# Half-array products of a recurrent layer: diagonal score blocks, and two column or row groups issued in turn

## The chip, the cores and the metric

The kernel runs on one core of a Trainium2 chip. Its time is the device time of one execution in microseconds (us), and the median of several executions is compared. The core's engines are called PE (TensorE, matrix products), DVE (VectorE), ACT (ScalarE), POOL (GpSimd) and SP (SyncE); PEld is PE's loading of weights.

## What is computed

One layer of a hybrid decoder on 2,048 tokens of width 1,024: a normalised and modulated input is projected, one half of the columns goes through a gated causal convolution, the other half through a gated linear recurrence with four heads of 128, the two are joined and projected out, and a mixture of 32 experts follows. The change touches the recurrence alone, which is worked out in chunks of 64 tokens:

```python
b = jnp.cumsum(lfh, axis=3)
q_dec = qh * jnp.exp(b)
k_inv = kh * jnp.exp(-b)
scores = jnp.einsum('bhncd,bhnsd->bhncs', q_dec, k_inv)
causal = jnp.tril(jnp.ones((CHUNK, CHUNK), dtype=bool))
scores = jnp.where(causal, scores, 0.0)
o_intra = jnp.einsum('bhncs,bhnse->bhnce', scores, vh)
k_end = kh * jnp.exp(b_last - b)
chunk_state = jnp.einsum('bhncd,bhnce->nbhde', k_end, vh)
def step(state, inp):
    d_state, a = inp
    return state * a[..., None] + d_state, state
o_inter = jnp.einsum('bhncd,nbhde->bhnce', q_dec, s_prev)
o = rms_norm(o_intra + o_inter, norm_gain)
```

Scores are wanted only inside a chunk of 64 tokens.

## The kernel before, in words

The mixer (`mixer_phase`) goes through the tokens in four blocks of 512 (`for t in range(NB)`). For each block PE first runs `project(t)`, the large input projection, while DVE does the convolution; then `steps(t)`, a list written out by hand per engine: FIRST for block 0, MIDDLE for blocks 1 and 2, FINAL for block 3, TAIL after them. Each engine follows its own list in order, and semaphores join them. A block has four tiles of 128 tokens, which is two chunks each. In PE's list, tile `i` has these steps:

- `("A", i)`, `scores` (L546): for each head the 128x128 products of all keys with all queries of the tile, into `pS`; DVE then copies those under the causal, chunk-wise mask into `scoreT` (`mask`, L1116). Behind it `scores` turns the decayed keys `ke` over (L551, into `pT`), for which it waits until DVE is done with the state before; ACT saves them in `scr` (L850).
- `("B", i)`, `state_sums` (L563): for the two chunks of the tile, `pD` and `pT` get keys times values; a chunk is 64 rows of the array, and the four heads of the first chunk are issued ahead of the four of the second.
- `("O", i)`, `outputs`: scores times values (L576), and then queries times state for the two chunks (L581), each 64 columns of the array, again four heads of the first chunk and then four of the second, all into `pO`.
- `("oT", i)` turns the gated outputs over (L594).

Between these steps PE's list places the output projection of tiles (`("y", w, half)`, L501), the turning of inputs (`("T", i)`, L416) and the router's steps (`("r", i)`, L511, and `("l", i)`, L518).

DVE's `next_state(t, i, 0)` (L1129 from `pD`) waits for the first chunk's sums, and `outputs` waits for that state. `next_state(t, i, 1)` (L1129 from `pT`) waits for the outputs of the tile, since it overwrites the state that they read. A product of f32 operands takes two passes on PE, each with its own weight load, so a step of four products shows as x8 in the trace, and L581 as x16.

Of the kernel before, what the change touches and what calls it, by code (L numbers as in the profile page):

```python
# [13 lines left out]
P = 128  # L14
# [5 lines left out]
NH = 4  # L20
# [4 lines left out]
NT = T // P  # L25
CH = 64
# [22 lines left out]
def wait(eng, sem, value):  # L49

    if isinstance(value, int) and value <= 0:
        return
    eng.wait_ge(sem, value)
# [26 lines left out]
def mixer_phase(nc, ap, c):  # L80

    with ExitStack() as ctx:
# [36 lines left out]
        qd, ki, ke = by_head(0), by_head(1), by_head(2)  # L119

        v = heads_buf[:, 3].rearrange("p (i n) -> p i n", i=NT)
        ob = sb("ob", [P, 2, DC])
        scr = sb("scr", [P, D])
# [8 lines left out]
        pS = ctx.enter_context(nc.psum_tensor("pS", [P, 512], F32))  # L132
        pO = ctx.enter_context(nc.psum_tensor("pO", [P, 512], F32))
        bank += [pS, pO]
        pD = ctx.enter_context(nc.psum_tensor("pD", [P, 512], F32))
        pT = ctx.enter_context(nc.psum_tensor("pT", [P, 512], F32))
# [34 lines left out]
        score_ready, masked, keT_psum, keT_ready = sem("score_ready"), sem("masked"), sem("keT_psum"), sem("keT_ready")  # L171
        dstate_ready, state_ready, o_ready, o_saved = sem("dstate_ready"), sem("state_ready"), sem("o_ready"), sem("o_saved")
# [226 lines left out]
        def _(pe):  # L399
# [135 lines left out]
            def scores(t, i):  # L535
                tok = slice(i * P, (i + 1) * P)
                if i == 0:
                    pe.wait_ge(exp_used, (t + 1) * 3 * NH)
                    pe.wait_ge(centred, (t + 1) * NCH)
                    if t == 0:  # L540
                        pe.wait_ge(mod_ready, 1)
                    wait(pe, yT_rec, t * NT)
                else:
                    pe.wait_ge(masked, t * NT + i)
                for h in range(NH):
                    last = nc.tensor.matmul(pS[:, h * P:(h + 1) * P], ki[:, h, tok], qd[:, h, tok], start=True, stop=True)  # L546
                last.then_inc(score_ready, 1)
                if i > 0:
                    pe.wait_ge(state_ready, t * 2 * NT + 2 * i)
                for h in range(NH):  # L550
                    last = nc.tensor.transpose(pT[:, h * P:(h + 1) * P], ke[:, h, tok], c.ident[:])  # L551
                last.then_inc(keT_psum, 1)

            def state_sums(t, i):
                pe.wait_ge(keT_ready, t * NT + i + 1)
                if i == 0:
                    pe.wait_ge(v_ready, (t + 1) * 4)
                if i >= 2:
                    pe.wait_ge(yT_rec, t * NT + i - 1)
                for s, out in ((0, pD), (1, pT)):  # L560
                    rows = slice(s * CH, (s + 1) * CH)
                    for h in range(NH):
                        last = nc.tensor.matmul(out[:, h * P:(h + 1) * P], scr[rows, (i % 2) * 512 + h * P:(i % 2) * 512 + (h + 1) * P],  # L563
                                                v[rows, i, h * P:(h + 1) * P], start=True, stop=True)
                    last.then_inc(dstate_ready, 1)

            def outputs(t, i):
                pe.wait_ge(masked, t * NT + i + 1)
                pe.wait_ge(state_ready, t * 2 * NT + 2 * i + 1)
                if i == 0:  # L570
                    pe.wait_ge(ln_rstd, t + 1)
                else:
                    pe.wait_ge(o_saved, t * NT + i)
                cols_of = lambda h: slice(h * P, (h + 1) * P)
                for h in range(NH):
                    nc.tensor.matmul(pO[:, cols_of(h)], c.scoreT[:, i % 2, cols_of(h)], v[:, i, cols_of(h)],  # L576
                                     start=(h == 0), stop=False, skip_group_check=True)
                for s in range(2):
                    at = i * P + s * CH
                    for h in range(NH):  # L580
                        last = nc.tensor.matmul(pO[s * CH:(s + 1) * CH, cols_of(h)], qd[:, h, at:at + CH],  # L581
                                                c.state[:, s, cols_of(h)], start=False, stop=(s == 1 and h == NH - 1),
                                                skip_group_check=True)
                last.then_inc(o_ready, 1)

            def turn_outputs(t, i):
                pe.wait_ge(o_gated, t * NT + i + 1)
# [92 lines left out]
        def _(act):  # L680
# [42 lines left out]
            def gates(t):  # L723
# [6 lines left out]
                for h in range(NH):  # L730
                    n = 8 + 2 * h
                    act.wait_ge(proj_ready, t * AU + n + 1)
                    if h == 0:
                        wait(act, o_ready, t * NT)
                        wait(act, keT_psum, t * NT)
                    A(ke[:, h], bank[n % 4][:], ACT.Sigmoid).then_inc(q_parts, 1)
                    A(qd[:, h], bank[n % 4][:], ACT.Copy).then_inc(q_parts, 1)
                    act.wait_ge(proj_ready, t * AU + n + 2)
                    A(ki[:, h], bank[(n + 1) % 4][:], ACT.Sigmoid).then_inc(q_parts, 1)
                    split_piece(t, NCH + h + 2)  # L740
# [193 lines left out]
        def _(dve):  # L934
# [177 lines left out]
                V.tensor_copy(yT[:, i % 2, 0:NH, :], cv[:, :, i * P:(i + 1) * P]).then_inc(yT_conv, 1)  # L1112

            def mask(t, i):
                dve.wait_ge(score_ready, t * NT + i + 1)
                V.copy_predicated(c.scoreT[:, i % 2].rearrange("p (h n) -> p h n", h=NH),  # L1116
                                  c.causal[:].bitcast(I32).unsqueeze(1).to_broadcast([P, NH, P]),
                                  pS[:].rearrange("p (h n) -> p h n", h=NH)).then_inc(masked, 1)

            def next_state(t, i, s):  # L1120

                m = 2 * i + s
                dve.wait_ge(dstate_ready, t * 2 * NT + m + 1)
                wait(dve, state_ready, t * 2 * NT + m)
                if s == 1:
                    dve.wait_ge(o_ready, t * NT + i + 1)
                for h in range(NH):
                    hc = slice(h * P, (h + 1) * P)
                    last = V.scalar_tensor_tensor(out=c.state[:, 1 - s, hc], in0=c.state[:, s, hc],  # L1129
                                                  scalar=decay[:, h, m:m + 1], in1=(pD, pT)[s][:, hc], op0=ALU.mult, op1=ALU.add)  # L1130
                last.then_inc(state_ready, 1)

            def save_outputs(t, i):
                dve.wait_ge(o_ready, t * NT + i + 1)
                if i >= 2:
                    dve.wait_ge(oT_psum, t * NT + i - 1)
                elif t < NB - 1:
                    dve.wait_ge(x_rstd, (t + 2) * NT)
                else:
                    dve.wait_ge(oT_psum, t * NT)  # L1140
                V.tensor_copy(ob[:, i % 2], pO[:]).then_inc(o_saved, 1)
# [1093 lines left out]
```

## Time and profile before

| | |
|---|---|
| Median of 3 runs | 1678.01 us (1675.81 to 1683.6) |
| The profiled execution's own time | 1675.42 us |
| Its span, first to last instruction | 1673.6 us |
| PE busy | 1534.5 us, 92% |
| DVE busy | 1210.7 us, 72% |
| ACT busy | 876.0 us, 52% |
| POOL busy | 369.0 us, 22% |
| Mean granted PE clock | 0.955 of full speed |

In the trace the four `steps` stretches lie at 196 to 303, 443 to 550, 690 to 794 and 934 to 1035 us; the projections stand between them; from about 1070 us on come the routing, the experts and the final sum. PE's matmuls are pipelined, so a matmul's shown duration (some 0.27 us for 128 columns) is longer than the distance between two. A PE row of the timeline joins neighbouring instructions of one line: its time runs from the first one's start to the last one's end.

### The profile page before, as it was taken

What the parts mean: (1) busy time and instruction counts of PE and PEld (TensorE: products, weight loads), DVE (VectorE), ACT (ScalarE), POOL (GpSimd) and SP (SyncE); (2) the same over time, 40 slices, a digit from 0 to 9 for tenths busy, and PEclk for the clock granted to TensorE, in tenths of its full rate; (3) what the DMA queues carried; (4) which work ended last, traced back from release to release, by engine and by line L of the source; (5) the groups of instructions that cost most, each with busy time, mean ns of one, the idle gap of its engine ahead of it and who ended that gap; (6) DMA issues with size and microseconds to landing.
All of it is one profiled execution on the core that took longest, in us unless ns stands there. A gap on an engine that the chain in (4) does not pass through costs nothing. (4 is left out here: it accounts for less than half of the span.)

```text
span 1673.6 us, 23834 instructions
## 1 busy us (share of the span) xinstructions
PE 1534.5 (92%) x7406; PEld 1121.5 (67%) x7407; DVE 1210.7 (72%) x1932; ACT 876.0 (52%) x1534; POOL 369.0 (22%) x396
## 2 busy tenths in 40 slices
PE   4799869999999999989999999848999999999974
PEld 2678754789765889765889665436677766776741
DVE  2487995497974597975597965486777888877837
ACT  3324372323463324564324353355778888877846
POOL 1000000000001000010000011114476667665640
PEclk8899989999999999999999999769999999999997
DMA  9453261323322332332322543269998998789959
GB/s 327 157 176 101 78 263 44 94 78 99 126 88 76 88 101 82 120 103 74 101 77 75 226 126 114 95 239 343 349 286 272 347 278 246 210 245 280 286 109 382
DMA packets 200421, 291.25 MB, mean 174 GB/s; under 512 B 10559, under 2 KB 158172, under 8 KB 200347
## 3 DMA queue, kind: packets, MB, share of 16 engines
q1 hardware_dynamic: 170816, 197.18, 34.5%
q0 software_dynamic: 29360, 92.99, 20.3%
q8 instruction: 45, 0.74, 0.2%
q14 instruction: 30, 0.24, 0.0%
q10 hardware_dynamic: 170, 0.10, 0.0%
HBM read 240.42 MB, written 59.26 MB: 179 GB/s over the span
## 5 line engine op out<-in xcount | busy, mean ns | idle before, releaser
L1000 DVE SCALAR_TENSOR_TENSOR cv<-late_rows,taps,cv 128x512 f32<-128x512 f32 x480 | 321.8, 747 | 0.0
L1921 DVE TENSOR_TENSOR w_rest<-wgu,w_high 128x1024 fp32r<-128x1024 f32 x192 | 234.0, 1223 | 89.7 <-ACT w_high L1844 87.8
L1844 ACT ACTIVATE w_high<-wgu 128x1024 fp32r x192 | 201.7, 1054 | 97.1 <-PE pgu L1789 74.5
L501 PE MATMUL bank<-wo,yT 128*128 128x512 f32 x512 | 224.2, 594 | 3.6 <-ACT hT L699 2.5
L472 PE MATMUL bank<-hT_high,tiles_operand 128*128 128x512 f32 x512 | 204.6, 400 | 9.6 <-DVE hT_operand L973 8.5
L473 PE MATMUL bank<-hT_operand,tiles_operand 128*128 128x512 f32 x512 | 203.9, 398 | 0.0
L474 PE MATMUL bank<-hT_high,win_operand 128*128 128x512 f32 x512 | 203.7, 398 | 0.0
L501 PEld LDWEIGHTS bank<-wo,yT 128*128 128x128 f32 x512 | 95.7, 190 | 118.3 <-issue 116.3
L1799 PE MATMUL py<-wd,hTe 128*128 x384 | 172.7, 592 | 1.8 <-DVE hTe L1944 0.9
L1787 PE MATMUL pgu<-w_high,x_high 128*128 128x512 f32 x384 | 156.7, 408 | 3.8 <-DVE x_rest L1936 3.8
L978 DVE TENSOR_TENSOR win_operand<-win,tiles_operand 128x2048 fp32r<-128x2048 f32 x48 | 109.9, 2290 | 58.1 <-ACT tiles_operand L721 58.0
L1788 PE MATMUL pgu<-w_rest,x_high 128*128 128x512 f32 x384 | 151.9, 396 | 0.0
L1789 PE MATMUL pgu<-w_high,x_rest 128*128 128x512 f32 x384 | 150.6, 392 | 0.0
L483 PE MATMUL bank<-tiles_operand,hT_operand 128*128 128x256 f32 x512 | 144.6, 283 | 0.0
L481 PE MATMUL bank<-tiles_operand,hT_high 128*128 128x256 f32 x512 | 144.6, 282 | 0.0
L482 PE MATMUL bank<-win_operand,hT_high 128*128 128x256 f32 x512 | 143.8, 281 | 0.0
L1799 PEld LDWEIGHTS py<-wd,hTe 128*128 128x128 f32 x384 | 72.4, 189 | 74.9 <-issue 71.3
L472 PEld LDWEIGHTS bank<-hT_high,tiles_operand 128*128 128x128 f32 x512 | 97.0, 189 | 34.5 <-issue 11.1
L1738 POOL DMA_INDIRECT y_dram<-yb,places x48 | 92.0, 1918 | 111.7 <-DMA y_dram<-yb,places 54.4
L474 PEld LDWEIGHTS bank<-hT_high,win_operand 128*128 128x128 f32 x512 | 97.0, 189 | 23.7
L473 PEld LDWEIGHTS bank<-hT_operand,tiles_operand 128*128 128x128 f32 x512 | 97.0, 189 | 23.3
L325 POOL DMA_DIRECT2D tiles<-x_in x16 | 8.7, 548 | 425.3 <-PE bank L483 411.8
(379 smaller groups left out, 2786.1 us busy)
## 6 DMA issues: line engine op xcount, KB each, us to landing
win<-w_in_in SPq DMA_DIRECT2D x64, 512.0 KB, 5.1
wgu<-w_gate_in SPq DMA_DIRECT2D x32, 1024.0 KB, 7.5
wgu<-w_up_in SPq DMA_DIRECT2D x32, 1024.0 KB, 12.5
wd<-w_down_in SPq DMA_DIRECT2D x32, 1024.0 KB, 12.4
win<-w_in_in SPq DMA_DIRECT2D x16, 1024.0 KB, 5.1
wo<-w_ada_in POOLq DMA_DIRECT2D x6, 2048.0 KB, 10.1
y_dram<-zeros POOLq DMA_DIRECT2D x17, 512.0 KB, 5.6
tiles<-x_in POOLq DMA_DIRECT2D x16, 512.0 KB, 6.1
```

Source lines behind the costliest of these rows:

```text
L472: nc.tensor.matmul(out[:], high[:, k, cols], hT_high[:, k, :], start=(k == 0), stop=False)
L473: nc.tensor.matmul(out[:], high[:, k, cols], hT_rest[:, k, :], start=False, stop=False)
L474: last = nc.tensor.matmul(out[:], rest[:, k, cols], hT_high[:, k, :], start=False, stop=(k == KD - 1))
L481: nc.tensor.matmul(to, hT_high[:, k, tok], high[:, k, :], start=(k == 0), stop=False)
L501: last = nc.tensor.matmul(out[:], yT[:, w % 2, k, :], wo[:, k, half * 512:(half + 1) * 512], start=(k == 0), stop=(k == KD - 1))
L1000: ins = V.scalar_tensor_tensor(out=cv[:, j], in0=u[:, j, w:w + T], scalar=tap, in1=cv[:, j], op0=ALU.mult, op1=ALU.add)
L1787: nc.tensor.matmul(pgu[s][:], x_high[:, k, :], w_high[:, k, :], start=(k == 0), stop=False)
L1788: nc.tensor.matmul(pgu[s][:], x_high[:, k, :], w_rest[:, k, :], start=False, stop=False)
L1789: last = nc.tensor.matmul(pgu[s][:], x_rest[:, k, :], w_high[:, k, :], start=False, stop=(k == KD - 1))
L1799: last = nc.tensor.matmul(py[half][:], hT[:, k, :], c.wd[:, bass.ds(slot, 1), k, half * 512:(half + 1) * 512].rearrange("p a n -> p (a n)" ...
L1844: A(w_high[:, QK * q:QK * q + QK, :], c.wgu[:, bass.ds(slot, 1), QK * q:QK * q + QK, :].rearrange("p a k n -> p (a k) n"), ACT.Copy).then_ ...
L1921: V.tensor_tensor(w_rest[:, part, :], c.wgu[:, bass.ds(slot, 1), part, :].rearrange("p a k n -> p (a k) n"), w_high[:, part, :].bitcast(F3 ...
```

## The change

`scores` computes only the two 64x64 diagonal blocks of each head, the first in the array's columns 0 to 63, the second in 64 to 127, in turn. `state_sums` and the second half of `outputs` issue the two chunks in turn, head by head, where they issued all heads of one chunk and then all of the other. The two semaphores that these steps raise are raised twice per tile, and their waits are counted anew; `next_state(t, i, 0)` now waits for the sums of both chunks.

```diff
                 for h in range(NH):
-                    last = nc.tensor.matmul(pS[:, h * P:(h + 1) * P], ki[:, h, tok], qd[:, h, tok], start=True, stop=True)
-                last.then_inc(score_ready, 1)
+                    for s in range(2):
+                        a, b = i * P + s * CH, h * P + s * CH
+                        last = nc.tensor.matmul(pS[s * CH:(s + 1) * CH, b:b + CH], ki[:, h, a:a + CH], qd[:, h, a:a + CH],
+                                                start=True, stop=True, skip_group_check=True)
+                        if h == NH - 1:
+                            last.then_inc(score_ready, 1)
...
-                for s, out in ((0, pD), (1, pT)):
-                    rows = slice(s * CH, (s + 1) * CH)
-                    for h in range(NH):
-                        last = nc.tensor.matmul(out[:, h * P:(h + 1) * P], scr[rows, (i % 2) * 512 + h * P:(i % 2) * 512 + (h + 1) * P],
-                                                v[rows, i, h * P:(h + 1) * P], start=True, stop=True)
-                    last.then_inc(dstate_ready, 1)
+                for h in range(NH):
+                    at = (i % 2) * 512 + h * P
+                    upper = nc.tensor.matmul(pD[:, h * P:(h + 1) * P], scr[0:CH, at:at + P], v[0:CH, i, h * P:(h + 1) * P],
+                                             start=True, stop=True)
+                    lower = nc.tensor.matmul(pT[:, h * P:(h + 1) * P], scr[CH:P, at:at + P], v[CH:P, i, h * P:(h + 1) * P],
+                                             start=True, stop=True)
+                upper.then_inc(dstate_ready, 1)
+                lower.then_inc(dstate_ready, 1)
...
-                for s in range(2):
-                    at = i * P + s * CH
-                    for h in range(NH):
-                        last = nc.tensor.matmul(pO[s * CH:(s + 1) * CH, cols_of(h)], qd[:, h, at:at + CH],
-                                                c.state[:, s, cols_of(h)], start=False, stop=(s == 1 and h == NH - 1),
-                                                skip_group_check=True)
-                last.then_inc(o_ready, 1)
+                at = i * P
+                for h in range(NH):
+                    left = nc.tensor.matmul(pO[0:CH, cols_of(h)], qd[:, h, at:at + CH], c.state[:, 0, cols_of(h)],
+                                            start=False, stop=h == NH - 1, skip_group_check=True)
+                    right = nc.tensor.matmul(pO[CH:P, cols_of(h)], qd[:, h, at + CH:at + P], c.state[:, 1, cols_of(h)],
+                                             start=False, stop=h == NH - 1, skip_group_check=True)
+                left.then_inc(o_ready, 1)
+                right.then_inc(o_ready, 1)
...
-                dve.wait_ge(dstate_ready, t * 2 * NT + m + 1)
+                dve.wait_ge(dstate_ready, t * 2 * NT + 2 * i + 2)
```

The order of PE's instructions for tile 0 of block 1 shows it. A row is a run of like products; `pS`, `pD`, `pT` and `pO` are the accumulators named above, `scr` holds the turned keys. Before:

```order
 L501 MATMUL bank<-wo,yT 128x512 x16
-L546 MATMUL pS<-heads_buf 128x128 x4
-L551 MATMUL pT<-ident,heads_buf 128x128 x4
-L563 MATMUL pD<-heads_buf,scr 128x128 x4
-L563 MATMUL pT<-heads_buf,scr 128x128 x4
-L576 MATMUL pO<-heads_buf,scoreT 128x128 x4
-L581 MATMUL pO<-state,heads_buf 64x128 x8
```

Here the four products of the first chunk stand ahead of the four of the second in L563, and likewise in L581. And with the change, at the same place:

```order
+L548 MATMUL pS<-heads_buf 64x64 x8
+L555 MATMUL pT<-ident,heads_buf 128x128 x4
+L566 MATMUL pD<-heads_buf,scr 128x128
+L568 MATMUL pT<-heads_buf,scr 128x128
...
+L582 MATMUL pO<-heads_buf,scoreT 128x128 x4
+L586 MATMUL pO<-state,heads_buf 64x128
+L588 MATMUL pO<-state,heads_buf 64x128
...
 L511 MATMUL bank<-ident,tiles 128x128 x8
```

The pairs L566, L568 and L586, L588 stand four times each in turn. No step changes its place among PE's other steps, and the orders of DVE, ACT, POOL and SP are as before; only the counts that they wait for differ.

## Rows read from the trace of the kernel before

**Rows 1.** The page: busy time by engine, and the granted clock by slice.

```profile
PE 1534.5 (92%) x7406; PEld 1121.5 (67%) x7407; DVE 1210.7 (72%) x1932; ACT 876.0 (52%) x1534; POOL 369.0 (22%) x396
...
PEclk8899989999999999999999999769999999999997
```

**Rows 2.** Windows: the four steps stretches, and one projection.

```profile
core 0: us, PE busy (x) PEld busy (x) DVE busy (x) ACT busy (x) POOL busy (x), PEclk, DMA share, GB/s
196.00:303.00 107.00, 86.04 (x439) 54.05 (x438) 76.13 (x154) 53.34 (x112) 6.22 (x9) 0.89 0.37 133
443.00:550.00 107.00, 102.71 (x467) 64.47 (x465) 71.47 (x137) 64.25 (x149) 9.37 (x14) 0.95 0.30 97
690.00:794.00 104.00, 99.66 (x466) 61.50 (x464) 71.29 (x136) 63.98 (x147) 9.38 (x14) 0.98 0.31 100
934.00:1035.00 101.00, 95.64 (x444) 57.74 (x442) 64.03 (x122) 48.41 (x115) 13.68 (x19) 1.00 0.52 172
559.50:690.00 130.50, 130.50 (x746) 113.97 (x746) 107.11 (x142) 42.41 (x46) 0.00 (x0) 1.00 0.31 89
```

**Rows 3.** Timeline of block 2, tile 3: start, time, engine, line, and idle before.

```profile
786.97 0.82 PE L563 MATMUL pD<-heads_buf,scr 64*128 64x128 f32 x5
787.52 0.37 PE L563 MATMUL pT<-heads_buf,scr 64*128 64x128 f32 x1
...
787.96 0.72 PE L563 MATMUL pT<-heads_buf,scr 64*128 64x128 f32 x5
788.16 1.12 DVE L1129 SCALAR_TENSOR_TENSOR state<-state,decay,pD 128x128 f32<-128x128 f32 x4 [4.56 <-PE pD L563]
...
788.61 1.09 PE L511 MATMUL bank<-ident,tiles 128*128 128x128 f32 x8
...
789.54 1.06 PE L576 MATMUL pO<-heads_buf,scoreT 128*128 128x128 f32 x8
790.53 1.58 PE L581 MATMUL pO<-state,heads_buf 128*64 128x128 f32 x16
```

**Rows 4.** Timeline of block 2, tiles 0 to 2, PE and DVE.

```profile
729.35 1.05 PE L546 MATMUL pS<-heads_buf 128*128 128x128 f32 x8
...
730.24 0.60 PE L551 MATMUL pT<-ident,heads_buf 128*128 128x128 f32 x4
...
731.53 0.82 PE L563 MATMUL pD<-heads_buf,scr 64*128 64x128 f32 x5 [0.69 <-ACT scr L850]
...
732.72 1.12 DVE L1129 SCALAR_TENSOR_TENSOR state<-state,decay,pD 128x128 f32<-128x128 f32 x4 [1.55 <-PE pD L563]
...
733.95 1.13 PE L576 MATMUL pO<-heads_buf,scoreT 128*128 128x128 f32 x8 [0.71 <-issue]
...
741.55 1.13 DVE L1129 SCALAR_TENSOR_TENSOR state<-state,decay,pD 128x128 f32<-128x128 f32 x4
...
743.18 2.05 PE L576 MATMUL pO<-heads_buf,scoreT 128*128 128x128 f32 x8
...
754.96 7.11 PE L501 MATMUL bank<-wo,yT 128*128 128x512 f32 x16
```

**Rows 5.** Timeline of block 3: tile 0's sums, and the router's step after tile 3.

```profile
971.78 0.82 PE L563 MATMUL pD<-heads_buf,scr 64*128 64x128 f32 x5 [1.74 <-ACT scr L850]
...
1033.79 1.09 PE L511 MATMUL bank<-ident,tiles 128*128 128x128 f32 x8 [1.09 <-DVE tiles L1089]
```

**Rows 6.** Timeline of block 0, tile 0: DVE ahead of the first state, and the mask.

```profile
227.63 5.24 DVE L954 SCALAR_TENSOR_TENSOR tiles<-wo,cols,tiles 128x1024 f32<-128x1024 f32 x4
...
233.02 1.12 DVE L1129 SCALAR_TENSOR_TENSOR state<-state,decay,pD 128x128 f32<-128x128 f32 x4
234.06 0.71 DVE L1116 COPY_PREDICATED scoreT<-causal,pS 128x512 f32<-128x512 int32 x1
```

**Rows 7.** Windows: the same steps, tile 0's scores to tile 2's, in blocks 2, 3, 1.

```profile
729.35:747.22 17.87, 15.79 (x129) 14.34 (x127) 10.50 (x25) 10.62 (x29) 2.75 (x4) 0.90 0.46 145
968.55:985.90 17.35, 14.21 (x129) 12.87 (x127) 12.55 (x28) 11.81 (x30) 4.50 (x6) 1.00 0.57 148
482.47:503.00 20.53, 18.45 (x129) 16.73 (x128) 10.50 (x25) 10.61 (x29) 2.78 (x4) 0.78 0.39 124
```

**Rows 8.** Windows: inside block 2's stretch, at the lower clock.

```profile
742.97:746.38 3.41, 3.41 (x19) 3.19 (x20) 1.44 (x5) 2.92 (x10) 0.00 (x0) 0.50 0.59 231
```

More of the change, by code:

```diff
@@ L733, in gates @@
                     if h == 0:
-                        wait(act, o_ready, t * NT)
+                        wait(act, o_ready, t * 2 * NT)
                         wait(act, keT_psum, t * NT)
@@ L1114, in mask @@
             def mask(t, i):
-                dve.wait_ge(score_ready, t * NT + i + 1)
+                dve.wait_ge(score_ready, 2 * (t * NT + i + 1))
                 V.copy_predicated(c.scoreT[:, i % 2].rearrange("p (h n) -> p h n", h=NH),
@@ L1122, in next_state @@
                 m = 2 * i + s
-                dve.wait_ge(dstate_ready, t * 2 * NT + m + 1)
+                dve.wait_ge(dstate_ready, t * 2 * NT + 2 * i + 2)
                 wait(dve, state_ready, t * 2 * NT + m)
                 if s == 1:
-                    dve.wait_ge(o_ready, t * NT + i + 1)
+                    dve.wait_ge(o_ready, 2 * (t * NT + i + 1))
                 for h in range(NH):
@@ L1133, in save_outputs @@
             def save_outputs(t, i):
-                dve.wait_ge(o_ready, t * NT + i + 1)
+                dve.wait_ge(o_ready, 2 * (t * NT + i + 1))
                 if i >= 2:
```

## The prediction

> **What bounds the kernel now.** I read the page first. PE is busy 92% of the span, and its clock is below full speed in the first slices, in a few around the middle and at the end [rows 1]. The windows by stage then show which engine has slack where the changed lines run. A projection is PE alone, 130.50 of 130.50 us. In the steps stretches of blocks 1, 2 and 3 PE is busy 102.71 of 107, 99.66 of 104 and 95.64 of 101 us, in block 0 86.04 of 107 [rows 2]. So time taken from PE in the steps of blocks 1 to 3 should mostly shorten the kernel, unless the next PE step waits for DVE or ACT. The timeline of single tiles tells where that is so.
>
> **The forms, and what alternating them takes away.** Eight passes of 128 columns need 0.89 us from the first start to the next step's first start (L546 at 729.35, L551 at 730.24 [rows 4]), that is 0.111 us each.
>
> *State sums (L563).* In rows 3 the first chunk's passes begin at 786.97 and the second's at 787.52, when five of the first chunk's eight have started, and three more run beside them. So the two halves of the array already work side by side, but only from the fifth pass on. Issued in turn, the second chunk starts with the first, and the step is 787.52 - 786.97 = 0.55 us shorter.
>
> *Outputs (L581).* The 16 passes take 1.58 us; a group of eight that follows a step of another array form takes 1.09 (L511 at 788.61) [rows 3]. Two column groups in turn should take what one takes: 1.58 - 1.09 = 0.49 us less.
>
> Here the Trainium skill has a rule (page "TensorE: Matmul & The Clock Gate", Part 3, the mechanism of row and column tiling): matmuls start and end strictly in program order. The trace disagrees: pT's first pass, ninth in program order, starts at 787.52 while pD's sixth to eighth are still to come [rows 3]. By the rule 16 passes of 0.111 would have been serial and alternating would save 8 of them, 0.89 us, in place of 0.55 and 0.49.
>
> *Scores (L546).* Eight passes of 128 columns become two column groups of eight passes of 64. No row shows such a pass. Bounds: half a 128-column pass, 0.055 us, with both groups side by side, 0.45 us for the step; or no faster than now, 0.89. To either come two changes of array form, to 64-column mode and back. One costs 0.99 - 0.89 = 0.10 us ahead of the first pass (L576 to L581, 789.54 to 790.53) and 1.09 - 1.05 = 0.04 to 0.05 behind it (L511 against L546) [rows 3, 4], so 0.30 for both. The step then takes 0.75 to 1.19 us, that is 0.14 less to 0.30 more than 0.89. I take 0.14 less, because L581's column groups do run beside each other.
>
> Extra semaphore counts and the longer wait of the first state cost nothing: in turn, both chunks' last passes end together, when pD's eighth ends now.
>
> **What of it reaches the end.** Four blocks, tile by tile.
>
> - Outputs: PE has other work right behind them or waits for the state that DVE makes from their end, so 0.49 counts in every tile but the last of block 3. There the router's step waits 1.09 us for DVE [rows 5], in a chain that starts at the state sums. 15 x 0.49 = 7.35 us.
> - State sums, tile 0: L576 is next, and it waits for the state, which DVE starts when pD is done (732.72 + 1.12 = 733.84, then L576 at 733.95, after 0.71 idle [rows 4]). pD is done no sooner, so PE idles 0.55 longer: 0. In block 0 DVE is behind anyway (ada sums until 232.87, state 233.02, mask 234.06 [rows 6]).
> - Tile 1: the state ends at 742.68 and could release L576 at 742.79 (0.11 later, as in tile 0); it starts at 743.18 [rows 4]. Of 0.55, 0.39 counts. Taken alike in four blocks: 1.56 us.
> - Tile 2: the router's step and an output projection (L501 at 754.96 [rows 4]) lie behind the sums, with nothing late: 4 x 0.55 = 2.20.
> - Tile 3: state ends 789.28, release 789.39, L576 at 789.54 [rows 3]: 0.15 counts, in three blocks: 0.45. Block 3 ends in the chain named above.
> - Scores: they count where PE itself is late behind them, tile 3 of every block and tile 0 of blocks 1 and 2. In block 0 DVE is late, in block 3's tile 0 ACT (1.74 us idle [rows 5]); in tile 1 the following state and in tile 2 the turning of keys wait for DVE. 6 x 0.14 = 0.84 (bounds: -0.84 to +1.8).
>
> Sum: 7.35 + 1.56 + 2.20 + 0.45 + 0.84 = 12.4 us.
>
> **The clock.** The same steps, tile 0's scores to tile 2's, take 17.87 us in block 2 at a mean clock of 0.90, and 17.35 in block 3 at 1.00 [rows 7]. Block 3 holds 1.74 - 0.69 = 1.05 us more waiting for ACT, so the lower level (1.2 in place of 2.4 GHz from 742.97 to 746.38 [rows 8]) cost 17.87 - 17.35 + 1.05 = 1.57 us, or 0.46 per us at that level. The clock fell after a stretch of short products broken by waits, and it did so in blocks 1 and 2, not in 3. The change puts less PE work into the same waits (tile 0 idles 1.26 in place of 0.71), so I add one such fall, 1.6 us.
>
> Net -10.8: from the profiled execution's 1675.4, 1664.6 us. The median of the runs, 1678.0, stands 2.6 above that execution, so I forecast a median of **1667 us**, 0.65% faster. About 0.5% is what a measurement of this kernel can tell from no change, 8.4 us.
>
> **Rivals.**
>
> 1. *The clock takes it back (slower).* For it: the clock fell to half in just these stretches [rows 7, 8], and alternating two groups leaves PE with the same waits and less work between them. Against it: block 3 ran them at 1.00. The low level already held (1 - 0.90) x 2 x 17.87 = 3.6 us of block 2's stretch and (1 - 0.78) x 2 x 20.53 = 9.0 of block 1's. At 0.46 per us the gain of 12.4 is gone with 27 us more at the low level; from 45 us more it is over 0.5% slower. If tiles 0 to 2 of blocks 1 to 3 (729.35 to 754.96, 25.6 us each) all ran low, that would be 64 us more, +29.5 - 12.4 = +17: a median of 1695. Chance 0.06. The Trainium skill ("TensorE: Matmul & The Clock Gate", A second HAM failure mode) says a PE that idles briefly between groups of matmuls swings between its levels; rows 8 agree that it happens here.
> 2. *The clock falls no more.* Shorter stretches may also miss every fall. Blocks 1 and 2 lose 3.6 + 9.0 = 12.6 us x 0.46 = 5.8 less: 1675.4 - 12.4 - 5.8 = 1657, median 1660. Chance 0.10.
> 3. *DVE bounds more than I see.* Every state waits for PE and every L576 for a state; where DVE is in the middle of a longer operation when PE comes earlier, the gain stays as idle time. If half lands: -6.2, with a fall -4.6, median 1673. For it: DVE is busy 71 of 107 us there [rows 2], and tiles 0, 1 and 3 show 0 to 0.39 us of room. Chance 0.28, no measurable change.
> 4. *The groups don't run side by side when issued in turn*, and the scores cost 0.30 more each: +1.8, median 1680. Against it: they do overlap now, from the fifth pass on. Chance 0.05, no change.
> 5. *Strict program order*, as the skill's rule has it: outputs 15 x 0.89, tile 2's sums 4 x 0.89, the rest as above, 13.35 + 3.56 + 2.85 = 19.8, median 1658 without a fall. The order of rows 3 speaks against it. Chance 0.02.
>
> **How the numbers follow.** My forecast has 0.49; it reaches from 1663 to 1671, with no to three falls more. Faster by over 0.5% (under 1669.6): nearly all of it, 0.46, with rivals 2 and 5: 0.58. Within: 0.03 of the forecast, rivals 3 and 4: 0.36. Slower: 0.06. The range goes from rival 2's 1660, with its own spread 1658, to between rivals 3 and 4, 1678.
>
> **What would show it.** In the changed profile L548's eight rows per group should reach L555 in 0.75 us; L566 and L568 should start together and be over 1.15 us after; L586 and L588 likewise 1.09. The idle time ahead of L582 in tile 0 should grow from 0.71 to some 1.26. The steps stretches of blocks 1 and 2 should be some 3.3 us shorter each, block 3's some 2.5; the projections unchanged. I am wrong if the state or the outputs take as long as now, if the idle time before PE's steps grows by as much as its work shrinks, or if the clock in rows 7's stretches stands under 0.8.

## The result, and the profile after

| | before | after |
|---|---|---|
| Median | 1678.01 us (5 runs) | 1666.58 us (5 runs, 1665.47 to 1669.88) |
| Ratio, 95% interval | | 0.9931 [0.9909, 0.9953] |
| The profiled execution's own time | 1675.42 us | 1669.88 us |
| Its span | 1673.6 us | 1668.1 us |
| Mean granted PE clock | 0.955 | 0.949 |

The changed kernel is 11.4 us faster by the medians, 0.7%. The prediction had 1667 us. Its profiled execution is the slowest of the five, 5.5 us faster than the one of before, and that difference has to be kept apart from the median's. "Half clock" below is a stretch in which the granted clock is 0.50, that is 1.2 in place of 2.4 GHz.

The page of the changed kernel, engines and granted clock by slice, can be held against [rows 1]:

```profile
PE 1523.9 (91%) x7533; PEld 1102.6 (66%) x7535; DVE 1210.4 (73%) x1932; ACT 875.9 (53%) x1534; POOL 369.5 (22%) x396
...
PEclk8799979999999999999999998759999999999997
```

PE is busy 10.6 us less (1534.5 to 1523.9), the other engines as before. In the clock row the dip behind the middle begins one slice earlier: the 25th of the 40, 1001 to 1043 us, reads 8 in place of 9, and that slice holds the end of block 3.

The timeline of the changed kernel, block 2, tile 0, PE (start, time, engine, line, idle before) can be held against [rows 4]. L548 is the scores, L555 turns the keys, L566 and L568 are the two groups of state sums, L582 scores times values, L586 and L588 the two groups of queries times state, L511 the router's step:

```profile
721.88 0.69 PE L548 MATMUL pS<-heads_buf 128*64 128x64 f32 x16
722.50 0.66 PE L555 MATMUL pT<-ident,heads_buf 128*128 128x128 f32 x4
723.84 0.37 PE L566 MATMUL pD<-heads_buf,scr 64*128 64x128 f32 x1 [0.69 <-ACT scr L857]
723.84 0.37 PE L568 MATMUL pT<-heads_buf,scr 64*128 64x128 f32 x1
...
724.72 0.27 PE L566 MATMUL pD<-heads_buf,scr 64*128 64x128 f32 x1
724.73 0.27 PE L568 MATMUL pT<-heads_buf,scr 64*128 64x128 f32 x1
726.30 1.13 PE L582 MATMUL pO<-heads_buf,scoreT 128*128 128x128 f32 x8 [1.30 <-issue]
727.36 0.32 PE L586 MATMUL pO<-state,heads_buf 128*64 128x128 f32 x1
727.36 0.32 PE L588 MATMUL pO<-state,heads_buf 128*64 128x128 f32 x1
...
728.38 1.09 PE L511 MATMUL bank<-ident,tiles 128*128 128x128 f32 x8
729.40 0.39 PE L548 MATMUL pS<-heads_buf 128*64 128x64 f32 x6
```

The two groups now start within 0.01 us of each other and run pass beside pass. The sums last from 723.84 to 725.00, 1.16 us, where they lasted 1.71. From the first pass of queries times state to L511 it is 1.02 us, where it was 1.51. Scores reach the turned keys in 0.62 us, where it was 0.89; but the scores start 0.09 us later behind L511 than before (1.02 in place of 0.93); this is called their entry below. And the idle time ahead of L582 is 1.30 us in place of 0.71: in tile 0 the shorter sums only make PE wait longer for the state, which DVE ends at 726.19, 0.11 us before L582 starts.

DVE of the changed kernel, the same block: tile 0's first state, and then from tile 0's outputs to tile 1's first state:

```profile
725.07 1.12 DVE L1136 SCALAR_TENSOR_TENSOR state<-state,decay,pD 128x128 f32<-128x128 f32 x4 [1.71 <-PE pT L568]
...
728.62 1.12 DVE L1136 SCALAR_TENSOR_TENSOR state<-state,decay,pT 128x128 f32<-128x128 f32 x4 [1.43 <-PE pO L588]
729.66 1.40 DVE L1087 SCALAR_TENSOR_TENSOR tiles<-bank,sums,grow 128x512 f32<-128x512 f32 x2
731.10 1.23 DVE L1092 TENSOR_TENSOR tiles<-tiles 128x1024 f32<-128x1024 f32 x1
732.24 0.72 DVE L1123 COPY_PREDICATED scoreT<-causal,pS 128x512 f32<-128x512 int32 x1
732.86 0.67 DVE L1148 COPY ob<-pO 128x512 f32<-128x512 f32 x1
733.46 1.11 DVE L1136 SCALAR_TENSOR_TENSOR state<-state,decay,pD 128x128 f32<-128x128 f32 x4
```

and PE's two steps that wait behind it, in tile 1 and at the turning of tile 2's keys:

```profile
734.67 1.13 PE L582 MATMUL pO<-heads_buf,scoreT 128*128 128x128 f32 x8 [0.24 <-issue]
...
738.17 0.66 PE L555 MATMUL pT<-ident,heads_buf 128*128 128x128 f32 x4 [0.89 <-DVE state L1136]
```

Behind the dots only the first DVE row has idle time ahead of it, and it waits for the outputs. So from tile 0's outputs to tile 1's state DVE's queue is full, and L582 at 734.67 follows it: what tile 1's sums and scores save beyond DVE's queue is idle time now.

The windows of the changed kernel, tile 0's scores to tile 2's, in blocks 2, 3 and 1 as in [rows 7]; then the stretches inside them at half clock, in blocks 1 and 3; then the stretch at the mixer's end:

```profile
721.88:736.65 14.77, 11.86 (x145) 10.30 (x146) 10.24 (x25) 9.37 (x25) 2.76 (x4) 1.00 0.54 170
956.54:974.95 18.41, 14.34 (x146) 12.57 (x147) 12.18 (x28) 10.87 (x27) 4.50 (x6) 0.81 0.57 164
480.61:496.99 16.38, 13.46 (x145) 11.79 (x146) 10.24 (x25) 9.37 (x25) 2.79 (x4) 0.90 0.49 154
485.08:488.50 3.42, 3.42 (x22) 3.19 (x24) 0.85 (x2) 1.80 (x7) 1.70 (x2) 0.50 0.36 141
959.50:966.40 6.90, 5.44 (x38) 4.96 (x40) 2.12 (x6) 4.34 (x15) 2.17 (x3) 0.51 0.35 140
1021.00:1034.60 13.60, 12.72 (x39) 8.99 (x40) 8.96 (x16) 3.63 (x8) 2.75 (x4) 0.50 0.54 164
```

In these two executions block 2's stretch lost its fall of the clock, block 3's got one of twice the length, and the end of block 3 got a long one that the kernel before did not have. Blocks 1 and 2 hold the same work and differ by 16.38 - 14.77 = 1.61 us for 3.42 us at half clock, 0.47 us per us; the prediction took 0.46 from the kernel before, blocks 2 and 3.

**Where the time went.** Distances between starts of steps, at full clock in both kernels (block 2, and block 3 for tile 1 of before), against the prediction's terms. "With the entry" counts the 0.09 us ahead of the scores in:

| part of a block | before | after | saved | predicted |
|---|---|---|---|---|
| outputs, tiles 0, 2, 3 | 1.51 | 1.02 | 0.49 each | 0.49 each |
| outputs of tile 1, to the turning of tile 2's keys | 2.90 | 2.44 | 0.46 | 0.49 |
| tile 0, sums to L582 | 2.42 | 2.46 | -0.04 | 0 |
| tile 0's outputs to L582 of tile 1, less the 0.49 | 8.07 | 7.30 | 0.28 | 0.39 |
| tile 2, sums to the next step | 1.61 | 1.09 | 0.52 | 0.55 |
| tile 3, sums to L582 | 2.57 | 2.46 | 0.11 | 0.15 |
| scores, tiles 0 and 3, with the entry, to the next step but one | 2.18, 1.33 | 2.05, 1.20 | 0.13 each | 0.14 each |
| sum over block 2 | | | 3.06 | 3.33 |

Block 1 is taken like block 2. In block 3 the last outputs, tile 3's sums and tile 0's scores don't count, which leaves 2.3. Blocks 1 to 3 together gave 3.06 + 3.06 + 2.3 = 8.4 us by the steps, where the prediction summed 9.2. Its remaining 3.2 us, for block 0, can't be read off, since the clock falls there in every trace: between its ends block 0 takes 103.6 us in the kernel before with 23.9 us at half clock, and in the changed kernel 100.7 with 27.3 (103.3 with 30.7 in the second profile below).

The two profiled executions by stretches, in us:

| stretch | before | after | difference | of it at half clock, before and after |
|---|---|---|---|---|
| up to block 0's first step | 199.7 | 200.7 | +1.0 | 27.3, 30.7 |
| block 0, to block 1's projection | 103.6 | 100.7 | -2.9 | 23.9, 27.3 |
| block 1, with its projection | 246.9 | 241.3 | -5.6 | 10.2, 3.4 |
| block 2 | 244.2 | 239.7 | -4.5 | 3.4, 0 |
| block 3, to the last pass of the output projection | 271.4 | 276.5 | +5.1 | 0, 20.5 |
| behind the mixer | 607.9 | 609.3 | +1.5 | 84.2, 87.4 |
| span | 1673.6 | 1668.1 | -5.5 | 149.0, 169.3 |

This pair is not a typical one. Every run on record has its granted clock, from which 2 x (1 - clock) x span is its time at half clock: 161 us on average over 55 runs of the kernel before, 163 over the 11 of the changed kernel. So on average the change adds 2 us at half clock, where the profiled pair differs by 20.

### The profile page after: what moved, and what is told of

Same layout as the page of the kernel before. It is cut to its first block and busy times, and to the rows that moved or that the text cites. A ratio compares the mean times of both kernels' runs of the same rounds, so it can differ in the third digit from the quotient of the medians.

```text
span 1668.1 us, 24089 instructions
## 1 busy us (share of the span) xinstructions
PE 1523.9 (91%) x7533; PEld 1102.6 (66%) x7535; DVE 1210.4 (73%) x1932; ACT 875.9 (53%) x1534; POOL 369.5 (22%) x396
## 6 DMA issues: line engine op xcount, KB each, us to landing
wo<-w_ada_in POOLq DMA_DIRECT2D x6, 2048.0 KB, 10.2
```

## The experiments

### Each of the three parts alone

Each kernel is the one before with one of the three hunks. Outputs alone:

```diff
+                at = i * P
+                for h in range(NH):
+                    left = nc.tensor.matmul(pO[0:CH, cols_of(h)], qd[:, h, at:at + CH], c.state[:, 0, cols_of(h)],
...
+                    right = nc.tensor.matmul(pO[CH:P, cols_of(h)], qd[:, h, at + CH:at + P], c.state[:, 1, cols_of(h)],
...
-                dve.wait_ge(o_ready, t * NT + i + 1)
+                dve.wait_ge(o_ready, 2 * (t * NT + i + 1))
```

> The kernel before with the outputs' two chunks in turn, nothing else of the change. Theory (two column groups run beside each other only as far as the queue reaches the second; in turn they do from the first pass): the 16 passes of the outputs take 1.09 us at the full clock in place of 1.58, and 15 of 16 steps land, 7.4 us less in all, ratio about 0.9956, give or take two falls of the clock (3 us). Rival (VectorE bounds the steps): the passes shorten alike, but the wait ahead of the next PE step grows, and under 4 us land. Rival (strict program order in the kernel before): the step would shorten by 0.89.

Measured: 1672.19 us (10 runs), ratio 0.9952 [0.9927, 0.9977], that is 8.1 us less with an interval of 3.9 to 12.2 (the medians alone, 1677.91 and 1672.19, differ by 5.7); the term was 7.35. The step takes 1.09 us, the sums 1.71, and the idle time ahead of tile 0's next product stays 0.71, as the kernel before had it.

State sums alone:

```diff
+                for h in range(NH):
+                    at = (i % 2) * 512 + h * P
+                    upper = nc.tensor.matmul(pD[:, h * P:(h + 1) * P], scr[0:CH, at:at + P], v[0:CH, i, h * P:(h + 1) * P],
...
+                    lower = nc.tensor.matmul(pT[:, h * P:(h + 1) * P], scr[CH:P, at:at + P], v[CH:P, i, h * P:(h + 1) * P],
...
-                dve.wait_ge(dstate_ready, t * 2 * NT + m + 1)
+                dve.wait_ge(dstate_ready, t * 2 * NT + 2 * i + 2)
```

> The kernel before with the state sums' two chunks in turn, nothing else. Theory: the 16 passes take 1.16 us in place of 1.71 in every tile, but only tile 2 keeps all of it, tiles 1 and 3 keep 0.1 to 0.4, tile 0 nothing: 4.2 us less in all, ratio about 0.9975; the idle time ahead of the first products of the outputs in tile 0 grows from 0.71 to 1.26 us. Rival (it all lands): 8.8 us less, idle time there unchanged. Rival (none lands): same time.

Measured: 1673.65 us, ratio 0.9968 [0.9945, 0.9991], 5.4 us less (1.5 to 9.2; 4.3 by the medians); the terms came to 4.2. Its idle times ahead of the scores times values, 1.30 us in tile 0, 0.07 to 0.09 in tile 1 and 0.27 in tile 3, show the part of the 0.55 us that is lost. The timeline of this kernel, block 2, tile 1, from the logits to that product (L578 here):

```profile
739.26 1.98 PE L518 MATMUL bank<-wroute,tiles 128*128 128x36 f32 x16
741.32 1.13 PE L578 MATMUL pO<-heads_buf,scoreT 128*128 128x128 f32 x8
```

From one start to the other it is 2.06 us, against 1.81 (1.80 by the rounded rows) in the kernel before at full clock, in block 3, from its logits to L576:

```profile
981.52 1.97 PE L518 MATMUL bank<-wroute,tiles 128*128 128x36 f32 x16
...
983.32 1.14 PE L576 MATMUL pO<-heads_buf,scoreT 128*128 128x128 f32 x8
```

So 0.25 of 0.55 are lost, 0.30 are kept. The 0.39 of the prediction was too much even without the other two parts.

Scores alone:

```diff
+                    for s in range(2):
+                        a, b = i * P + s * CH, h * P + s * CH
+                        last = nc.tensor.matmul(pS[s * CH:(s + 1) * CH, b:b + CH], ki[:, h, a:a + CH], qd[:, h, a:a + CH],
...
-                dve.wait_ge(score_ready, t * NT + i + 1)
+                dve.wait_ge(score_ready, 2 * (t * NT + i + 1))
```

> The kernel before with the diagonal score blocks in two column groups, nothing else. Theory: from the scores' first pass to the turning of keys 0.62 us in place of 0.89, of which 0.15 goes into the two changes of array form outside that stretch, so 0.12 to 0.14 per step is left, and 6 steps land: 0.8 us, which the time can't show (ratio 0.999 to 1.000). Rival (the changes of form cost more than the halved passes give): slower by up to 2 us, each step after the scores later than in the kernel before.

Measured: 1681.07 us, ratio 1.0011 [0.9988, 1.0034]: no difference that can be measured, and a term of 0.84 us can't be seen so. Its median is 3.2 us above that of the kernel before beside it, and its ten runs have 171 us at half clock on average where the kernel before has 161, so this says nothing against the steps. Its trace gives the step: 0.62 us to the turned keys, 0.09 us of entry. It also shows something else. The timeline of this kernel, block 2, where tile 2's scores (L548) stand directly behind tile 1's queries times state (L585), which here are issued one group after the other:

```profile
744.74 1.25 PE L585 MATMUL pO<-state,heads_buf 128*64 128x128 f32 x13
745.73 0.27 PE L548 MATMUL pS<-heads_buf 128*64 128x64 f32 x1
745.83 0.27 PE L585 MATMUL pO<-state,heads_buf 128*64 128x128 f32 x1
745.84 0.22 PE L548 MATMUL pS<-heads_buf 128*64 128x64 f32 x1
745.94 0.27 PE L585 MATMUL pO<-state,heads_buf 128*64 128x128 f32 x1
...
746.05 0.27 PE L585 MATMUL pO<-state,heads_buf 128*64 128x128 f32 x1
```

The scores of the first column group start while three passes of the second group, ahead of them in program order, have not. With scores cut in two column groups the two steps overlap at their seam.

The three ratios add up to the whole: -0.48 - 0.32 + 0.11 = -0.69%, and the whole change has -0.69%. The intervals are wide (by the medians the three come to 6.8 us, the whole to 11.4 and 8.7), so this only says that no part hides a large cost of another.

### How far apart the groups may be issued

The changed kernel, but two heads (four passes) of one group before the other has its turn, in sums and outputs:

```diff
-                for h in range(NH):
-                    at = (i % 2) * 512 + h * P
...
+                for half in range(2):
+                    for g, out in ((0, pD), (1, pT)):
+                        for h in (2 * half, 2 * half + 1):
+                            at = (i % 2) * 512 + h * P
```

> The changed kernel, but sums and outputs issue two heads (four passes) of one chunk, then two of the other, and so on. Theory (the second group starts once the fifth pass of the first one starts, so three passes can wait in a group while others are let by): with four passes in a row the second group starts with the first, within 0.12 us, and the steps stay at 1.16 to 1.3 and 1.09 to 1.2 us, so the time is that of the changed kernel, ratio about 0.993. Rival (the groups run beside each other only when issued strictly in turn): the steps lie half way, 1.4 and 1.3 us, and 3 to 5 us of the gain are lost, ratio about 0.996.

Measured: 1667.03 us, ratio 0.9924 [0.9898, 0.995], the same as the changed kernel. The sums take 1.26 us in place of 1.16, the outputs 1.14 in place of 1.09. Timeline of this kernel, block 2, tile 0, the sums (one line for both groups here; told apart by `pD` and `pT`):

```profile
726.26 0.37 PE L568 MATMUL pD<-heads_buf,scr 64*128 64x128 f32 x1 [0.69 <-ACT scr L857]
726.28 0.37 PE L568 MATMUL pT<-heads_buf,scr 64*128 64x128 f32 x1
...
727.15 0.27 PE L568 MATMUL pD<-heads_buf,scr 64*128 64x128 f32 x1
727.26 0.27 PE L568 MATMUL pT<-heads_buf,scr 64*128 64x128 f32 x1
```

In program order four `pD` passes stand ahead of the first `pT` pass. It still starts 0.02 us behind the first of them, past three that wait. In the kernel before, with eight ahead, it starts when five have started and three wait [rows 3]. In both, three passes of a busy group are overtaken. So strict alternation isn't needed for most of the gain, and the last 0.1 us comes from it.

### The change once more, and three ways to spend the idle time

The changed kernel a second time:

> The changed kernel once more, beside the three versions built on it. Theory (11 us of PE time gone from the steps, plus or minus falls of the clock): ratio 0.991 to 0.995. In a second profile the steps keep their lengths (sums 1.16, outputs 1.09, scores to turning 0.62 us at the full clock), while the falls of the clock may lie elsewhere; where they do, the clock is chance. Rival (the clock follows the order of work): the same falls, in the first step of block 1, in the first step of block 3 and behind its last state.

Measured: 1669.43 us (6 runs), ratio 0.9939 [0.9915, 0.9963]: the result stands. The steps have the same lengths; the profiled execution is at half clock for 3.4 us in block 1 and 10.2 at the mixer's end, and not in block 3.

The first way moves tile 1's scores ahead of tile 0's outputs in blocks 1 to 3, into the 1.30 us of idle time (`"K"` is the turning of keys, split off from the scores):

```diff
-                     ("y", 1, 1), ("A", 0), ("B", 0), ("O", 0), ("r", 0), ("A", 1), ("B", 1), ("l", 0), ("O", 1),
+                     ("y", 1, 1), ("A", 0), ("K", 0), ("B", 0), ("A", 1), ("O", 0), ("r", 0), ("K", 1), ("B", 1), ("l", 0), ("O", 1),
```

> The changed kernel with tile 1's scores ahead of tile 0's outputs in blocks 1 to 3, where PE waits 1.30 us for the first state. Theory (tile 0's sums give nothing since VectorE's state is what the outputs wait for, so other PE work fits there for nothing): the scores' 0.69 us lie inside the wait, the outputs of tile 0 start no later, and tile 1's keys, which then wait for the next state, start 0.3 us earlier in each of three blocks: 1 us less than the changed kernel, below what the time can show. Rival (the wait is PE's own, by the change of array form): the outputs start 0.7 us later and nothing is won.

Measured: 1660.34 us, ratio 0.9886 [0.9861, 0.9912], 9.1 us under the changed kernel's 1669.43 beside it. Timeline of this kernel, block 2: tile 1's scores (L547), and scores times values of tiles 0 and 1 (L584):

```profile
723.50 0.69 PE L547 MATMUL pS<-heads_buf 128*64 128x64 f32 x16
724.86 1.13 PE L584 MATMUL pO<-heads_buf,scoreT 128*128 128x128 f32 x8 [0.68 <-issue]
...
733.23 1.13 PE L584 MATMUL pO<-heads_buf,scoreT 128*128 128x128 f32 x8 [0.46 <-issue]
```

The expectation had 1 us and missed. Its steps came much as it said: tile 0's idle time falls from 1.30 to 0.68, tile 1's rises from 0.24 to 0.46, and over block 2, at full clock in both, the two kernels' starts stay 1.43 us apart from its begin to its end, so nothing is gained there. The gain shows where the changed kernel's clock had fallen. Against its first profile it is 1.6 us in block 1 (3.4 us at half clock there, none here), 2.9 in block 3 (6.8, none), and 4.5 at the mixer's end (13.6, here 3.4), 9.0 of 10.1 in all. Against its second, which had fewer falls in these places, it is 5.8 of 9.7; 2.0 more lie ahead of block 1 and 1.8 behind the mixer, where this edit moves no work. Over the runs the first way has 148 us at half clock on average and the changed kernel beside it 162. At 0.46 per us that is 6.5 of the 9.1 us; the rest stays open.

The second way puts half an output projection ahead of the router's step that waits for DVE at the end of block 3 (L511, [rows 5]), and turns tile 2's outputs over in `pD`, tile 3's in `pT`:

```diff
-                     ("B", 3), ("r", 2), ("O", 3), ("l", 2), ("r", 3), ("oT", 2), ("oT", 3), ("l", 3)]
+                     ("B", 3), ("r", 2), ("O", 3), ("l", 2), ("oT", 2), ("ytail", 0), ("r", 3), ("oT", 3), ("l", 3)]
```

> The changed kernel, with half an output projection (3.4 us of dense PE work) ahead of the router's step that waits for VectorE and ScalarE behind block 3's last state. Theory (the wait of 1.1 to 2 us there costs the gain of the last tile, and the fall of the clock behind it costs 3 to 5 us in the profile of the change): 2 us less than the changed kernel without the fall and 4 to 7 where it fell; ratio against the kernel before 0.990 to 0.992, and no low clock from 1015 to 1045 us. Rival (the chain of VectorE and ScalarE sets the end there, not PE): same time as the changed kernel.

Measured: 1661.64 us, ratio 0.9894 [0.987, 0.9917], 7.8 us under the changed kernel beside it. The timeline at that place, first the changed kernel:

```profile
1018.24 1.97 PE L518 MATMUL bank<-wroute,tiles 128*128 128x36 f32 x16
1021.88 1.97 PE L511 MATMUL bank<-ident,tiles 128*128 128x128 f32 x8 [1.66 <-DVE tiles L1096]
```

and this one:

```profile
1020.06 7.10 PE L501 MATMUL bank<-wo,yT 128*128 128x512 f32 x16 [1.03 <-ACT yT L874]
1027.00 1.04 PE L511 MATMUL bank<-ident,tiles 128*128 128x128 f32 x8
```

The 1.66 us wait for DVE is covered (the half projection takes 7.10 us, where the expectation wrote 3.4), L511 takes 1.04 us in place of 1.97, and its clock stays up. The window from 1012 to 1042 us, of the changed kernel and then of this one:

```profile
1012.00:1042.00 30.00, 28.06 (x125) 18.19 (x124) 17.89 (x39) 9.08 (x23) 3.31 (x5) 0.77 0.35 105
```

```profile
1012.00:1042.00 30.00, 28.33 (x140) 17.13 (x140) 18.34 (x40) 10.12 (x28) 3.31 (x5) 1.00 0.28 95
```

From tile 3's scores to the step behind the output projection (L445) the changed kernel takes 53.6 us and this one 47.4, 6.2 less. Not all of it is the clock. The kernel before ran this stretch at full clock, and so did this one:

```profile
1017.36 1.05 PE L546 MATMUL pS<-heads_buf 128*128 128x128 f32 x8
...
1066.21 1.84 PE L445 MATMUL pS<-ones,win 128*128 128x1 f32 x16
```

```profile
1003.97 0.69 PE L548 MATMUL pS<-heads_buf 128*64 128x64 f32 x16
...
1051.33 1.84 PE L445 MATMUL pS<-ones,win 128*128 128x1 f32 x16
```

The kernel before takes 48.9 us at full clock, with the scores changed alone 48.6, and this one 47.4. So about 1.3 us are the covered wait, and 4.9 are the changed kernel's 13.6 us at half clock, 0.36 per us (an estimate: the sums and outputs are taken to change nothing here, since L511 comes 16.2 us behind tile 3's scores with them and without). Over the runs this kernel has 148 us at half clock on average, as the first way has.

The third way is both edits, and also half an output projection moved from ahead of tile 0's scores to behind its turned keys, to cover PE's wait of 0.69 us for ACT there (the list is shown against the first way's):

```diff
-                     ("y", 1, 1), ("A", 0), ("K", 0), ("B", 0), ("A", 1), ("O", 0), ("r", 0), ("K", 1), ("B", 1), ("l", 0), ("O", 1),
+                     ("A", 0), ("K", 0), ("y", 1, 1), ("B", 0), ("A", 1), ("O", 0), ("r", 0), ("K", 1), ("B", 1), ("l", 0), ("O", 1),
```

> The tail of v5 and the early scores of v1, and in blocks 1 to 3 half an output projection between tile 0's turned keys and its sums, where PE waits 0.69 us (1.74 in block 3) for ScalarE. Theory: 0.7 us more in blocks 1 and 2, nothing in block 3 where ScalarE is late by itself, and fewer falls of the clock in tile 0, since dense work stands between the short products: 3 to 6 us less than the changed kernel, ratio 0.989 to 0.991. Rival (falls of the clock don't follow the waits): as v5, with as many falls in the blocks as in the changed kernel.

Measured: 1672.22 us (12 runs), ratio 0.9963 [0.9944, 0.9983]. This missed: it is 12 us over the first way and 2.8 over the changed kernel. The timeline of this kernel, block 1, tile 0:

```profile
467.77 7.11 PE L501 MATMUL bank<-wo,yT 128*128 128x512 f32 x16 [1.25 <-ACT hT L708]
477.42 0.69 PE L547 MATMUL pS<-heads_buf 128*64 128x64 f32 x16 [2.54 <-DVE heads_buf L1081]
...
478.53 7.03 PE L501 MATMUL bank<-wo,yT 128*128 128x512 f32 x16
```

The half projection had been the cover of another wait. With it moved, PE reaches tile 0's scores before DVE has made their keys, and idles 2.54 us there to save 0.69: 1.85 lost, and block 1 is 1.87 us longer than in the second way. In block 2 the wait is 2.54 us again, in block 3 5.75. The clock fell too, in all three blocks (3.4, 3.4 and 6.8 us).

The first two ways together, without that move, and the second way once more beside it:

> The changed kernel with two list edits and no more: in blocks 1 to 3 tile 1's scores stand ahead of tile 0's outputs (as in v1_scores_early), and in block 3 half an output projection stands ahead of tile 3's router step (as in v5_tail); the half projection that v4_all moved behind tile 0's turned keys is back in its place. In v4_all PE waited some 2.5 us ahead of tile 0's scores of block 1 for the keys that DVE makes, and the half projection that could have filled that wait came behind it. Theory (v4_all lost by that fill, and the two other edits add up): no low clock from 470 to 1000 us and none at the end of block 3, a ratio to the kernel before of 0.983 to 0.988, about 1653 to 1658 us, 2 to 8 us under v5_tail's 1661.6. Rival (falls of the clock come where they come, and the two edits only shift them): at least one stretch of 3.4 us or more at the low level, and a time of 1660 us or more.

> v5_tail once more, beside v6_scores_tail on the same chip. If its gain over the changed kernel comes from the place of the half projection, the ratio to before is again 0.987 to 0.992 and no clock falls behind block 3; if the fall at block 3's end was missed by chance, it shows again, with 5 us more.

Measured: 1660.24 us, ratio 0.9892 [0.9875, 0.991], and 1662.84 us, ratio 0.9911 [0.989, 0.9932]. Blocks 1 to 3 ran at full clock, as in the first way. But the end of block 3 had a stretch at the low level, and the half projection there took 8.80 us in place of 7.10; timeline and window of the first two ways together:

```profile
1017.58 8.80 PE L501 MATMUL bank<-wo,yT 128*128 128x512 f32 x16 [1.03 <-ACT yT L876]
...
1017.80:1021.20 3.40, 3.40 (x5) 1.33 (x5) 2.77 (x9) 0.70 (x3) 1.67 (x2) 0.50 0.54 190
```

So the rival held, and the forecast of 1653 to 1658 us missed: the two edits do not add up, and the pair is no faster than the first way alone. The second way's place for the half projection again gave no fall behind block 3 when it stood alone.

The time at half clock from block 1 to the mixer's end, one profiled execution each, then the mean over each kernel's runs for the whole span, in us:

| kernel | block 1 | block 2 | block 3 | end | whole span, mean (runs) | median of the runs |
|---|---|---|---|---|---|---|
| before | 10.2 | 3.4 | 0 | 0 | 161 (55) | 1678.01 |
| outputs alone | 3.4 | 3.4 | 6.8 | 10.2 | 162 (10) | 1672.19 |
| sums alone | 3.4 | 0 | 3.4 | 10.2 | 159 (10) | 1673.65 |
| scores alone | 0 | 0 | 6.8 | 0 | 171 (10) | 1681.07 |
| changed | 3.4 | 0 | 6.8 | 13.6 | 164 (5) | 1666.58 |
| changed, again | 3.4 | 0 | 0 | 10.2 | 162 (6) | 1669.43 |
| two heads a turn | 3.4 | 0 | 3.4 | 10.2 | 157 (8) | 1667.03 |
| first way | 0 | 0 | 0 | 3.4 | 148 (6) | 1660.34 |
| second way | 3.4 | 0 | 0 | 0 | 148 (6) | 1661.64 |
| second way, again | 3.4 | 0 | 0 | 0 | 154 (4) | 1662.84 |
| first and second | 0 | 0 | 0 | 3.4 | 149 (5) | 1660.24 |
| third way | 3.4 | 3.4 | 6.8 | 3.4 | 158 (12) | 1672.22 |

## Why the prediction was right

- **The forms.** Two groups issued in turn take what one takes: outputs 1.09 us, sums 1.16, both groups starting together, as the overlap from the fifth pass on in [rows 3] had promised. The scores' lower bound was the right one to take: 0.62 + 0.09 ahead + 0.05 behind is 0.76 us, forecast 0.75. Rivals 4 and 5 fall with these rows. On rival 5, the Trainium skill (page "TensorE: Matmul & The Clock Gate", Part 3) has matmuls start strictly in program order; the runs disagree, with a ninth pass ahead of the sixth [rows 3], a fifth ahead of the second, and scores ahead of the outputs before them.
- **What reaches the end.** For blocks 1 to 3 the forecast summed 9.2 us, and 8.4 were found by the steps; block 0's 3.2 are not shown. The outputs, three fifths of the 12.4, were right to 0.03 us in each tile. The term that was mis-sized is tile 1's sums, 0.39 where 0.28 to 0.30 came. It was read as the distance from DVE's state (742.68 plus 0.11) to L576 at 743.18 [rows 4]. But [rows 8] put the low clock at 742.97, before that start, so that L576 was itself late: in block 3, at full clock, it stands 1.81 us behind the logits' start, in block 2 1.91. Less that 0.10 the row would have given 0.29. The rest are 0.03 to 0.04 us a step, in tile 0, in tile 2 and ahead of tile 2's keys. In tile 0 the later first state, which the prediction put at nothing, costs this: it starts 1.23 us behind the sums' first pass, before 1.19.
- **Rival 3**, DVE as the bound, is right in part: it takes 0.25 of tile 1's 0.55 in the sums alone, and the turning of tile 2's keys waits 0.89 us for the state, where it waited 0.23. In blocks 1 to 3 all that fell short is 0.8 us of 9.2, not half.
- **The clock.** The term, 3.4 us more at half clock, was right in size, and the reason given for it was not shown. Over the runs the changed kernel has 2 us more than the kernel before, with a standard error of 2.5. The prediction looked for one more fall in the tiles of the blocks. In the first profiled execution blocks 1 to 3 have 3.4 us less at half clock, and the end of block 3, a place that the prediction had not named, has 13.6 more. That the median came out within 1 us of the forecast, and 2.4 above it the second time, is partly luck: single runs of the changed kernel lie up to 5 us apart, and block 0's share was never shown. The price of a fall, 0.46 us per us, was right in the tiles of blocks 1 to 3 (0.47 between blocks 1 and 2 of the changed kernel, 1.6 us in block 1 between the changed kernel and the first way), and too high at the end of block 3 (0.36).
- **Rival 1**, the clock takes back the gain, did not come: the medians are down by 11.4 us and, the second time, by 8.7. What it had missed is the place: [rows 7, 8] showed falls in the blocks, and not that the end of block 3, with 1.09 us of waiting ahead of L511 [rows 5], could fall as well. The first and second ways, with 9 to 15 us less at half clock than the changed kernel, are 15 to 18 us faster than the kernel before.

## What to carry over

Here products that fill half of the array's rows or columns, issued so that the two halves take turns, cost what one half costs; the gain counts only where PE is what the next step waits for, and that is read tile by tile, from rows at full clock only. Behind such a change look for the idle time that it opens: here moving 0.7 us of other products into it, or covering one 1.66 us wait, gave a further 8 to 9 us, of which the steps account for nothing and for 1.3 us; over their runs these kernels spent 9 to 15 us less at half clock, which covers part of the rest. And a step that is moved to cover a small wait may already be covering a larger one, so read what comes up in the place that it leaves. One profiled execution is a poor measure of the clock: compare the granted clock of all runs.

## What was not expected of the hardware

In the three places where it shows (the kernel before, two heads a turn, the seam in the scores alone), three passes of a busy group of the array wait while passes of the other group, behind them in program order, go by; this also overlaps the last passes of one step with the first of the next, where they use different columns. And a stretch at half clock has no single price: 0.4 to 0.5 us per us in the tiles of blocks 1 to 3, 0.1 (the first way's 3.4 us) to 0.5 at the end of block 3, where PE also waits, and 0.29 as the slope of time against time at half clock over the 55 runs of the kernel before. What makes the clock fall in one block and not in another stays open. The first way has the shorter idle time in tile 0, and blocks 1 to 3 have no fall in either kernel that has it without the moved half projection. The third way has the same 0.68 us and falls in all three: during the 5.75 us wait for keys in block 3, 1.2 us behind the wait of 2.54 in block 2, and 19 us behind that in block 1. No run here separates the wait from the place.
